# Unread identity matmuls in TensorE's order around the last column sum of a norm

### Which function is being tuned?

```python
def rms_norm(x, gain):
    xf = x.astype(jnp.float32)
    y = xf * lax.rsqrt(jnp.mean(xf * xf, axis=-1, keepdims=True) + EPS)
    return (y * gain.astype(jnp.float32)).astype(x.dtype)

for i in range(2):                      # first block
    u = rms_norm(h, mixer_norm[i])
    h = h + (attention(u) if i == 0 else gated_deltanet(u))
    h = h + conv_glu_ffn(rms_norm(h, ffn_norm[i]))

for i in range(2):                      # second block
    h = modulate(rms_norm(x, ffn_norm[i, 0]), shift0, scale0)
    x = x + 0.5 * gate0 * swiglu(h)
    h = modulate(rms_norm(x, mix_norm[i]), shift1, scale1)
    x = x + gate1 * (conv_mixers(h) if i == 0 else pool_moba_mixers(h))
    h = modulate(rms_norm(x, ffn_norm[i, 1]), shift2, scale2)
    x = x + 0.5 * gate2 * swiglu(h)
return rms_norm(x, final_norm)
```

### What does the change do?

`warm_pe` issues a number of matmuls of the identity with the first 256 columns of the constants into an accumulator bank that nothing reads before it is started anew. It is called at two places of `norm_pe`: once ahead of the wait for the last tile's square where `ADDED[k]` is 7 (norms 2, 4, 5, 7, 8 and 10), with one matmul, and behind the last column sum of norms 1 to 9, with three to five. No wait and no semaphore is added, and the sum's own semaphore is raised by the last sum as before.

```diff
+        WARM = {1: 5, 2: 3, 3: 5, 4: 5, 5: 4, 6: 5, 7: 5, 8: 4, 9: 5}
+
+        def warm_pe(bank, count):
+
+            for n in range(count):
+                nc.tensor.matmul(ps[:, bank, 0:T], ident, consts[:, 0:T], start=True, stop=True)
+
         def norm_pe(pe, k):
             pe.wait_ge(sq_ready, 8 * k + 1)
             if ADDED[k] > 1:
                 pe.wait_ge(sq_added, adds_until(k, ADDED[k] - 1))
             for c in range(ADDED[k] - 1, C):
+                if c == ADDED[k] == C - 1:
+                    warm_pe(6, 1)
                 if c >= ADDED[k]:
                     pe.wait_ge(sq_ready, 8 * k + c + 1)
                 last = nc.tensor.matmul(ps[:, norm_bank(k), 0:T], ones, u[:, c], start=(c == ADDED[k] - 1), stop=(c == C - 1))
             last.then_inc(ss_ready, 1)
+            if k in WARM:
+                warm_pe(1 if k in (1, 9) else 6, WARM[k])
```

### Where does the old version spend its time?

How to read it: one execution, slowest core, us unless ns; L and a number is a source line. 1 busy time by engine, 2 the same in 40 slices (tenths; PEclk the granted TensorE clock), 3 DMA queues, 4 the chain that set the end, 5 groups by cost and what they waited for, 6 DMA issues and landing times.

```text
span 1958.4 us, 29543 instructions
## 1 busy us (share of the span) xinstructions
PE 1856.3 (95%) x11760; PEld 1606.3 (82%) x11760; DVE 1284.2 (66%) x2174; ACT 950.8 (49%) x1618; POOL 83.1 (4%) x161
## 2 busy tenths in 40 slices
PE   7679999989999999999999999899999999889998
PEld 6568888878888888888888888788888888768887
DVE  5537888544444217888788959498978884236664
ACT  3346665345345326765555421565555552146553
POOL 0000001000000000001000100010101010000000
PEclk9889999999999999999999999999999999999999
DMA  5116558433222236558687844488868884335552
GB/s 192 54 50 218 187 191 301 156 114 118 87 98 93 70 117 210 196 188 312 218 293 281 328 157 140 171 302 286 326 237 298 278 317 165 118 118 175 192 183 97
DMA packets 102374, 373.84 MB, mean 191 GB/s; under 512 B 11392, under 2 KB 11552, under 8 KB 101984
## 3 DMA queue, kind: packets, MB, share of 16 engines
q1 hardware_dynamic: 79920, 289.88, 42.5%
q0 software_dynamic: 22320, 82.09, 12.2%
HBM read 370.85 MB, written 1.08 MB: 190 GB/s over the span
## 4 chain that ended last, share of the span: by engine, by line
PE 91%; DVE 5%; ACT 2%; issue 1%; DMA 0%; DVEq 0%; SPq 0%; ACTq 0%
PE ps L437 38%; PE ps L438 19%; PE ps L1024 8%; PE ps L380 3%; PE ps L1039 3%; PE ps L1661 3%; PE ps L1840 2%; PE ps L1687 1%; PE ps L755 1%; PE ps L1135 1%; PE ps L1146 1%; PE ps L444 1%; PE ps L443 1%; PE ps L442 1%; PE ps L855 1%
## 5 line engine op out<-in xcount | busy, mean ns | idle before, releaser
L437 PE MATMUL ps<-u_halves,weights_hi 128*128 128x512 f32 x2176 | 775.9, 401 | 15.1 <-DVE u_halves L341 10.4
L438 PE MATMUL ps<-u_halves,weights_lo 128*128 128x256 f32 x2176 | 615.6, 283 | 0.0
L420 DVE TENSOR_TENSOR weights_lo<-weight_ring,weights_hi 128x1024 fp32r<-128x1024 f32 x408 | 499.0, 1223 | 120.1 <-ACT weights_hi L414 119.5
L414 ACT ACTIVATE weights_hi<-weight_ring 128x1024 fp32r<-128x1024 f32 x408 | 428.5, 1055 | 210.0 <-PE ps L438 197.9
L437 PEld LDWEIGHTS ps<-u_halves,weights_hi 128*128 128x128 f32 x2176 | 413.9, 190 | 116.9 <-DVE u_halves L341 12.0
L438 PEld LDWEIGHTS ps<-u_halves,weights_lo 128*128 128x128 f32 x2176 | 416.8, 192 | 0.0
L437 PE MATMUL ps<-act_halves,weights_hi 128*128 128x512 f32 x952 | 334.5, 396 | 0.0
L438 PE MATMUL ps<-act_halves,weights_lo 128*128 128x256 f32 x952 | 267.1, 281 | 0.0
L437 PEld LDWEIGHTS ps<-act_halves,weights_hi 128*128 128x128 f32 x952 | 178.6, 188 | 42.7
L438 PEld LDWEIGHTS ps<-act_halves,weights_lo 128*128 128x128 f32 x952 | 179.9, 189 | 0.0
L608 DVE SCALAR_TENSOR_TENSOR ffn_tiles<-ffn_tiles,cond 128x1024 f32<-128x1024 f32 x144 | 175.4, 1220 | 3.1 <-DMA ffn_tiles<-in_ada 2.9
(11 more groups left out here) (256 smaller groups left out, 2055.3 us busy)
## 6 DMA issues: line engine op xcount, KB each, us to landing
weight_ring<-in_w SPq DMA_DIRECT2D x545, 512.0 KB, 3.7
ffn_tiles<-in_ada POOLq DMA_DIRECT2D x144, 512.0 KB, 5.4
gdn_tiles<-gates_scratch POOLq DMA_DIRECT2D x8, 512.0 KB, 5.3
arena<-in_alibi POOLq DMA_DIRECT2D x1, 1536.0 KB, 6.5
h<-in_x SPq DMA_DIRECT2D x4, 256.0 KB, 4.7
out<-u SPq DMA_DIRECT2D x1, 1024.0 KB, 3.9
consts<-in_consts SPq DMA_DIRECT2D x1, 704.0 KB, 10.0
cond<-in_cond SPq DMA_DIRECT2D x1, 512.0 KB, 10.7
```

The lines of the kernel that those rows point to most:

```text
L414: nc.scalar.activation(w_hi[:, m % SPLIT], ring[:, n % RING], ACT.Copy).then_inc(hi_ready, 1)
L420: nc.vector.tensor_tensor(w_lo[:, m % SPLIT], ring[:, n % RING], w_hi[:, m % SPLIT].bitcast(F32), ALU.subtract).then_inc(lo_ready, 1)
L437: nc.tensor.matmul(ps[:, bank], hi, halves, start=start, stop=False, skip_group_check=True)
L438: return nc.tensor.matmul(ps[:, bank, 0:T], lo, halves[:, 0], start=False, stop=stop, skip_group_check=True)
```

### How fast was the old version?

| what | before |
|---|---|
| time, median of 3 | 1951.89 us (1950.36 to 1958.43) |
| profiled execution | 1960.19 us |
| its span | 1958.4 us |
| mean granted TensorE clock of the span | 0.976 |
| TensorE matmul busy | 1856.3 us, 95% |
| VectorE busy | 1284.2 us, 66% |
| ScalarE busy | 950.8 us, 49% |
| TensorE's share of the chain of waits | 91% |

### Did it help?

About level: a run takes 0.23% less time than it did.

| | before | after |
|---|---|---|
| time, median of 19 executions each | 1952.51 us (1943.15 to 1959.86) | 1949.1 us (1944.17 to 1951.71) |
| ratio | | 0.9977, 95% interval 0.9966 to 0.9988 |
| span of the profiled execution | 1958.4 us | 1945.2 us |
| mean granted clock of that span | 0.976 | 0.984 |

The change is worth 0.23%, 4.5 us by the ratio. The two profiled executions differ by more, 13.2 us in span, because the kernel before varies by 16.7 us from one execution to the next and its profile is near its upper end. The changed kernel varies by 7.5 us.

The account below looks back on a forecast made before the run. TensorE, busy for 95% of the span, was taken to bound the kernel. Two seams at 2.85 us and seven at 1.4 gave 15.5 us; three quarters, 12 us, were counted: 1940 us, range 1933 to 1953.

Parts of the forecast that it names:

- two seams at 2.85 us and seven at 1.4: At the nine seams between sublayers: time won if filler keeps TensorE at 2.4 GHz after the pause, 15.5 us in all.
- deduction for pauses that stay: Small pauses ahead of last columns and after filler, and first columns at VectorE's pace: three quarters counted, 12 us.
- The strongest way to the other side: At seams: clock falls early, five filler products take 4.36 us, delaying the next stage 1.8 us; 1966 us; slower: 0.06.

### Why the prediction missed

The prediction was 1940 us, 12 us less; the change brought 4.5 us by the ratio (0.9977), a median of 1949.1 against 1952.5. That lies inside the stated range of 1933 to 1953, but it is little more than a third of the saving forecast, and not for a reason that the prediction named.

**What held.** TensorE bounds the kernel at the seams between sublayers, its pause there lets the granted clock fall to 1.2 GHz, and most of the loss comes after the pause. In two profiles of the kernel before, the clock fell at nine and at eight of the nine seams; in the changed kernel's at none. The filler fits into the pause: five products take 2.32 us (2.18 was reckoned), and the first products start 2.59 us after the last sum, 2.58 before. Measured by the times at which weight units are finished, the seams take 16.3 us less than in the first profile of before and 12.5 us less than in a second. The sum of two seams at 2.85 us and seven at 1.4, 15.5 us, and the 12 us after a deduction for pauses that stay, were about right for the seams (two measured 2.35 and 2.77, seven 1.36 to 1.73); no such deduction was needed in the changed kernel's profile, and the second profile of before has one drop less and one shorter.

**What failed** is the step that stood silently behind the sum: that removing the drops changes nothing else, so that the products beyond the seam run as fast as before. They don't. Nearly all weight units of a feed-forward stage take 2.77 us, or nearly all 2.83 us, with the clock at 2.4 GHz in both cases. A unit is 128x1024 weights, eight products of a high and eight of a low half. Which of the two times a stage gets differs between executions of one kernel and it holds from the start of the stage until an extra product changes it (once, in 60 stages, it changed without one). 3.4 to 3.7 us a stage hang on it, as much as two usual drops. In four profiles of kernels with drops at the feed-forward entries, 13 of 24 stages began at 2.77 us (2, 5, 3 and 3 of six); in four with five products of filler there and no drops, 2 of 24 (1, 1, 0 and 0). That is 2.75 slower stages more in each execution, and at about 3.6 us each some 10 us are given back. 12.5 to 16.3 us less 10 leaves 2.5 to 6.3, and 4.5 were measured. The split holds within a chip: on one, 5 and 3 of six against 1, on another 3 against 0. Eight profiles size it roughly. The executions without a kept trace allow another estimate: the 19 of the changed kernel lost 15.0 us less of clock on average than 38 of before, run in other sets (30.4 against 45.4); 77 to 87% of such a loss at the seams was real time in three profiles with drops (18.5 of 23.9, 12.5 of 15.4, 16.3 of 18.8), so 12 to 13 us; and the mean span fell by 4.7 us, from 1951.5 to 1946.8. That puts what was given back at 7 to 8 us. Why a stage that starts behind filler, with no drop, so often runs at the slower time was not found.

**That this is the main cause** is shown by the traces and by making the unit time equal. The second profile of before and the changed kernel's have spans of 1945.0 and 1945.2 us: the changed kernel takes 12.5 us less at the seams and 13.3 us more in the feed-forward stages, five of which run at 2.83 us against one. With two unread 128-column products inserted early in each feed-forward stage, all six stages turned to or stayed at 2.77 us in both kernels (one profile of each; one stage went back for its last dozen units), and the change was then worth 15.6 us (1949.7 against 1934.2 us) in place of 3.4 between the medians without them. A part of that is longer drops in the kernel before with these products; against its executions with as high a mean clock as without them (0.975 to 0.980) it is 12.5 us. And with filler at the six feed-forward entries alone, 9 to 11 us of seams by the traces, the time hardly moved (ratio 0.9995), while filler at the three other seams, worth 3.3 to 5.0 us and followed by products that don't show the two times, gave about 4 (0.9979). The intervals of these two ratios overlap.

**The strongest way to the other side** was that the clock falls all the same, the filler runs at 1.2 GHz and delays the next stage. It was seen in no profile: no drop came at any of the 54 seams that had filler, in seven profiles.

**The base.** The profile of before was of an execution of 1960.2 us, 8 us above the median. I took the saving from it and put it on the median. It was a rather rich source (18.8 us of clock lost, 15.4 in a second profile), but what made that execution long was above all that four stages ran at 2.83 us; the second, with one such, took 1946.8 us, and 9.8 of the 13.4 us between their spans lie in the feed-forward stages, 3.8 at the seams.

### What carries over to other kernels?

Where a profile shows TensorE at 1.2 GHz after a pause, unread products in the pause can hold 2.4 GHz, and delay nothing if they end before the next real one could start; count the saving in the stretch after the pause, not in the pause. Then compare the time of one repeated unit of work in the steady part of each stage before and after: a long stream of products can settle into one of several rates at the same clock, and 2% of a long stage is more than the seam. And take more than one profile when executions spread by more than the saving that is looked for.

### What did the runs show of the hardware?

- **Two steady rates at one clock.** Alternating 512-column and 256-column products of fp32r data take 1.04 or 1.06 us for three pairs (0.347 or 0.353 us a pair) at a granted clock of 1.00. A stage keeps its rate for 190 us if nothing breaks the stream; where it does, the place in the cycle of three pairs decides. A unit is eight such pairs, and in the slower rate units go 2.831, 2.831, 2.818 us in turn. The first unread product inserted in a slow stage turned it to the faster rate in five cases of five behind a unit of 2.818 or 2.819 us and in none of ten behind one of 2.826 to 2.832; in these ten the second one came behind a unit of 2.818 or 2.819 us and turned all ten. The faster rate stayed under every such product. Once a stage went back to the slower rate with no inserted product, late, at a unit that took 2.92 us. Why there are two rates, and why a start from filler at full clock so often gives the slower one, was not found. The Trainium skill, "TensorE: Matmul & The Clock Gate", section "Back-to-back issue gap", gives for an isolated product at full clock a gap of its columns at 2.4 GHz and 2.5 ns more. That would be 325 ns for such a pair, an estimate from the page; both measured rates, 347 and 353, are above it.
- **The drops vary from one execution to the next, and the filler stops them.** In three profiles of kernels without any filler 26 of 27 seams had a drop; in seven profiles of kernels with filler none of the 54 seams that had it did. The seam of norm 4 lost 3.41 us of clock in one profile of before and 1.71 in another, and that of norm 5 1.71 and nothing. The Trainium skill, same page, "Part 1: The HAM clock gate", says that the gate watches activity in a free-running window, so that the number of products at 1.2 GHz at a kernel's start differs between its runs; these traces agree as to variation, which they show behind pauses inside the kernel. In its section "Terms" it prices lost clock at its length times the missing share of the clock. By that the nine seams cost 18.8 us, and the times of the units say 16.3, as part of the drops fell into pauses.
